# Adding both expert rows of a token to the residual by accumulating DMA transfers at the end of a two-layer encoder trunk

## The chip, the cores and the metric

One Trainium2 chip, one core. The metric is the device time of one execution in microseconds (us); lower is better. Three runs of the kernel before took 2085.07, 2086.82 and 2087.65 us, median 2086.82.

## What is computed

An encoder trunk of two layers on 1024 tokens of 1024 channels, all in float32. Each layer is a token mixer (a spatial-gating one in layer 0, a pooling one in layer 1) and a mixture of experts, each added to the residual; one RMSNorm ends it. The change touches only the last two steps: the sum over a token's two experts and the final norm.

```
for i in range(DEPTH):
    h = rmsnorm(x, norm_mix_g[i])
    x = x + (sgu_mixer(h, ...) if i % 2 == 0 else pool_mixer(h, ...))
    h = rmsnorm(x, norm_ffn_g[i])
    x = x + hierarchical_moe(h, ...)
return rmsnorm(x, final_norm_g)

def hierarchical_moe(h, ...):
    ...
    yb = expert_block(...)          # silu(x w_gate) * (x w_up), then w_down, blocks of 128 rows
    y_sorted = yb.reshape(n_blocks * EXPERT_BLOCK, d)[dest]
    out = segment_sum(y_sorted * w_sorted[:, None], tok, num_segments=n_tok)
```

## The kernel before

The program is written engine by engine, in one function, `encoder_trunk`, with five blocks (SyncE from L279, GpSimd from L484, TensorE from L621, ScalarE from L1041, VectorE from L1443). The order on each engine is the order of the code, and semaphores that are waited for by number tie the engines together. Matrix products in float32 are made of three products of a high and a low part: ScalarE copies a weight tile to `w_hi`, VectorE makes `w_lo`, and TensorE multiplies.

The residual `x_res` stays in SBUF as 8 tiles of 128 tokens by 1024 channels (512 KiB each). The experts work in items: GpSimd gathers 128 rows of the normed input, TensorE makes the three expert products of the item, ScalarE scales the rows by the token's gate (`weighted_rows`, L1272) and GpSimd scatters them with an indirect transfer to `y_rows[L]` in HBM (`scatter_rows`, L567). There, token n's two weighted rows stand at 2n and 2n + 1, so that a tile of 128 tokens has 1 MiB in 128 pieces of 8 KiB. Each scatter counts 16 on the semaphore `scattered`.

What follows the last scatter of layer 1 is the closing step. In the kernel before:

- SyncE waits for all scatters (L429) and then issues the loads of `y_rows[1]`, two rows per token, in the order of tiles: four tiles of 1 MiB into `comb` (L435), three into `closing`, that is the weight ring `raw` and the tile `vbias` (L437), and the last as two transfers of 512 KiB into `spatial` and `sbias` (L439, L440). All nine go out without a wait between them.
- Tiles 1, 3, 5 and 6 (`PE_TILES`) are summed by TensorE (`add_rows`, L1017): matmuls by an identity put the residual tile and the two rows into a pair of PSUM banks, the residual part ahead of the loads. ScalarE copies the two banks back into `x_res` (L1101).
- Tiles 0, 2, 4 and 7 (`DVE_TILES`) are summed by VectorE (`add`, L1468): upper row + lower row (L1474), then the residual + that (L1476).
- For each tile in order, ScalarE squares it with a sum along the row (L1053) and takes the root (L1058), VectorE takes the reciprocal (L1450) and scales the tile by it and by the gain (L1454, into `hn`), and SyncE stores it to the output (L480, 512 KiB).

VectorE's order there is written out by hand in `step_of` (L2057): which tile it adds and which it norms, in turn.

Of the kernel before, what the change touches and what calls it, by code (L numbers as in the profile page):

```python
# [18 lines left out]
P = 128  # L19
D = 1024  # L20
SEQ = 1024
TT = SEQ // P
# [17 lines left out]
PE_TILES, PE_PAIR = (1, 3, 5, 6), (0, 6, 2, 4)  # L40
DVE_TILES = (0, 2, 4, 7)
BLK = P
LISTED = SEQ
BPE = LISTED // BLK
EXTRA = 2 * SEQ // BLK
# [16 lines left out]
def encoder_trunk(nc, A, out):  # L62
    ctx = ExitStack()
    with ctx:
# [3 lines left out]
        def sems(phase, names, arrays):  # L68

            def one(n):  # L70
                return ctx.enter_context(nc.semaphore(f"{phase}_{n}"))
            made = {n: one(n) for n in names} | {n: [one(f"{n}{i}") for i in range(k)] for n, k in arrays.items()}
            return namedtuple("Sems", made)(**made)
# [61 lines left out]
        def pair_rows(L, t):  # L135
            if L == 0 or t < COMBS:
                two = comb[t % COMBS]
                return two[:, 0, :], two[:, 1, :]
            if t < TT - 1:
                return closing[t - COMBS][:, 0, :], closing[t - COMBS][:, 1, :]  # L140
            return spatial[:, :], sbias[:, :]

        def pair_landed(L, t):
            if L == 0:
                return g.comb[t % COMBS], 16 * (t // COMBS + 1)
            if t < COMBS:
                return g.comb[t], 16 * (TT // COMBS + 1)
            return g.rows_in[t - COMBS], 32 + (32 if t == TT - 1 else 16)
        x_hi = a_hi[:, 0:2, :].rearrange("p a (k t) -> p (a k) t", t=P)
        x_lo = a_lo[:, 0:2, :].rearrange("p a (k t) -> p (a k) t", t=P)  # L150
        x1_hi = a_hi[:, 3:5, :].rearrange("p a (k t) -> p (a k) t", t=P)
# [67 lines left out]
        def fold_group(a, y, at):  # L219
# [18 lines left out]

        g = sems("g", ["consts", "cast", "init", "lists_ready", "gain_first", "gain_ready", "small",
                       "eps", "sq", "std", "rstd", "waited", "hn", "t_full", "t_hi", "t_lo", "out_stored", "last_dn",  # L240
                       "pe_summed", "pe_added",
                       "fold_raw", "fold_left", "fold_hi", "fold_lo", "fold_full", "fold_out", "fold_stored"],
                 {"rows_in": HT, "comb": COMBS})
        RINGS = ["hi", "lo", "used"]
        s = sems("sgu", RINGS + ["full", "ev_act", "ev_dve", "v_sq", "v_gelu", "v_chain", "v_std",
                                 "v_scaled", "gated", "y_hi", "y_lo"],
                 {"raw": RING})
        q = sems("pool", RINGS + ["full", "ev_act", "ev_dve", "chain", "d_ready", "d_hi", "d_lo"],
                 {"raw": RING})
        ROUTE = ["rw_ready", "x_t", "lg_full", "lg_read", "slots", "slot_oh", "ids_full", "first", "w_full", "tab", "weighted",  # L250
                 "exps", "g_shifted", "e_shifted", "chosen", "ranked", "placed", "listed", "small", "second", "rows", "row_full", "table",
                 "xc_act", "xc_dve", "summed"]
# [27 lines left out]
        def _(sp):  # L280
# [58 lines left out]
            def moe(L, next_weights):  # L339
# [88 lines left out]

                sp.wait_ge(M.scattered, 16 * n)  # L429
                yv = y_rows[L].rearrange("(t p k) d -> p t k d", p=P, k=2)  # L430
                for t in range(TT):
                    if t >= COMBS and L == 0:
                        sp.wait_ge(M.added, t - COMBS + 1)
                    if L == 0 or t < COMBS:
                        sp.dma_start(comb[t % COMBS], yv[:, t, :, :]).then_inc(g.comb[t % COMBS], 16)  # L435
                    elif t < TT - 1:
                        sp.dma_start(closing[t - COMBS], yv[:, t, :, :]).then_inc(g.rows_in[t - COMBS], 16)  # L437
                    else:
                        sp.dma_start(spatial[:, :], yv[:, t, 0, :]).then_inc(g.rows_in[t - COMBS], 16)  # L439
                        sp.dma_start(sbias[:, :], yv[:, t, 1, :]).then_inc(g.rows_in[t - COMBS], 16)  # L440
                return n

            def pool_in(u):
                kc = u % PV
                sp.wait_ge(q.lo, u + 1)
                sp.dma_start(raw[:, u % RING, :], A["b_w_in"][0, kc * P:(kc + 1) * P, :]).then_inc(q.raw[u % RING], 16)

            def pool_first(n):

# [10 lines left out]
            def pool_out(hf, base):  # L460

                for r in range(PO):
                    sp.wait_ge(q.lo, base + r + 1)
                    slot = (base + r) % RING
                    sp.dma_start(raw[:, slot, :], folded[r * P:(r + 1) * P, :]).then_inc(q.raw[slot], 16)
                    if hf and r == RING - 1:
                        sp.wait_ge(q.d_lo, HALVES * KC)
                        for j in range(GU):
                            first_gu(1, j)
# [15 lines left out]
        def _(pool):  # L485
# [26 lines left out]
            def moe(L):  # L512
# [54 lines left out]
                def scatter_rows(i, meta, rows):  # L567
                    pool.wait_ge(M.y_out, 2 * (i + 1))
                    waited()
                    pool.indirect_dma_start(  # L570
                        out=y_rows[L][:, :],
                        out_offset=bass.IndirectOffsetOnAxis(ap=meta[:, 1:2], axis=0),
                        in_=rows.rearrange("p n f -> p (n f)"), in_offset=None,
                        bounds_check=2 * SEQ - 1, oob_is_err=False).then_inc(M.scattered, 16)
# [37 lines left out]
                scatter(n - 3)  # L612
                scatter_rows(n - 2, meta_s, y_sb)
                scatter_rows(n - 1, meta_g, end_y)

            moe(0)
            load_gain(3, A["norm_ffn_g"][1])
            moe(1)


        @block.tensor  # L621
        def _(pe):
# [355 lines left out]
            for hf in range(HALVES):  # L978
# [33 lines left out]
                        project(kc, (2, 3), True)  # L1012
                for kc in range(RING if hf else 0, KC):
                    project(kc, range(HT), True)
            n = moe(1, lambda k: pe.wait_ge(q.ev_dve, BANKS + k + 1))

            def add_rows(b, first, last, rows):  # L1017
                for c in range(2):
                    done = pe.matmul(bank[b + c][:, :], ident, rows[:, c * 512:(c + 1) * 512], start=first, stop=last)
                return done  # L1020

            for b, t in zip(PE_PAIR, PE_TILES):
                if b == 2:
                    pe.wait_ge(m[1].y_out, 2 * (n - 1))
                if b == 4:
                    pe.wait_ge(m[1].y_out, 2 * n)
                add_rows(b, True, False, x_res[:, t, :])
            for i, (b, t) in enumerate(zip(PE_PAIR, PE_TILES)):
                landed, count = pair_landed(1, t)
                upper, lower = pair_rows(1, t)  # L1030
                pe.wait_ge(landed, count)
                add_rows(b, False, False, upper)
                add_rows(b, False, True, lower).then_inc(g.pe_summed, 1)

# [5 lines left out]
        def _(act):  # L1042
            def copy(dst, src):
                return nc.scalar.activation(dst, src, ACT.Copy)  # L1044

            def split(M, slot_raw, slot, src, loads, used):
                act.wait_ge(M.raw[slot_raw], 16 * loads)
                act.wait_ge(M.used, used)
                copy(w_hi[:, slot, :], src).then_inc(M.hi, 1)

# [43 lines left out]
            def norm_added(L, n, h, base, t):  # L1094

                at = base + t
                if L == 1 and at in PE_TILES:
                    i = PE_TILES.index(at)
                    act.wait_ge(g.pe_summed, i + 1)
                    for c in range(2):  # L1100
                        copy(x_res[:, at, c * 512:(c + 1) * 512], bank[PE_PAIR[i] + c][:, :]).then_inc(g.pe_added, 1)  # L1101
                    act.wait_ge(g.pe_added, 2 * i + 2)
                elif L == 1:
                    act.wait_ge(m[L].added, DVE_TILES.index(at) + 1)
                else:
                    act.wait_ge(m[L].added, at + 1)
                st = n - 8 if L == 1 else 0
                square(h, base, t, st)
                root(n, t, st)
# [251 lines left out]

            act.sem_inc(q.ev_act, BANKS)
            def unit(u):
                split(q, u % RING, u % RING, raw[:, u % RING, :], u // RING + 1, u + 1)

            def v_banks(hf, banks=range(BANKS)):
                for c in banks:
# [76 lines left out]
        def _(dve):  # L1444
# [12 lines left out]
            def normed_tile(n, h, base, t, st=0):  # L1457
                inverse(n, t, st)
                scaled_tile(n, h, base, t, st)
# [8 lines left out]
            def add(L, t):  # L1468

                M = m[L]  # L1470
                upper, lower = pair_rows(L, t)
                landed, count = pair_landed(L, t)
                dve.wait_ge(landed, count)
                nc.vector.tensor_tensor(upper, upper, lower, ALU.add).then_inc(rt.summed, 1)  # L1474
                dve.wait_ge(rt.summed, t + 1 if L == 0 else TT + DVE_TILES.index(t) + 1)
                nc.vector.tensor_tensor(x_res[:, t, :], x_res[:, t, :], upper, ALU.add).then_inc(M.added, 1)  # L1476
# [577 lines left out]
            moe(1)  # L2054

            dve.wait_ge(g.gain_ready, 16 * 4)
            for step_of in ((0, None), (2, 0), (None, 1), (4, 2), (None, 3), (None, 4), (7, 5), (None, 6), (None, 7)):  # L2057
                adding, norming = step_of
                if adding is not None:
                    add(1, adding)  # L2060
                if norming is not None:
                    normed_tile(8 + norming // HT, norming // HT, norming // HT * HT, norming % HT, norming // HT)


# [58 lines left out]
```

## Time and profile before

| | |
|---|---|
| runs (us) | 2085.07, 2086.82, 2087.65; median 2086.82 |
| the profiled execution | 2087.47 us, of which the span from first to last instruction is 2085.8 us |
| TensorE busy | 97% of the span |
| VectorE, ScalarE, GpSimd busy | 76%, 65%, 14% |
| moved by DMA | 559.38 MB, mean 268 GB/s |
| TensorE's granted clock | 0.982 of full speed, mean |

The span begins with the first instruction and ends with the last one; the execution's own time is 1.67 us longer. Busy shares are averages over the whole span. The closing step is only its last 34 us, so views of that stretch are read apart. Times in the rows are in us from the span's start, unless marked ns.

### The profile page before, as it was taken

Reading aid. Unit: us, or ns where it says so; the run is one execution under the profiler, and the core shown is the slowest. Engines: PE = TensorE matmul, PEld = TensorE weight load, DVE = VectorE, ACT = ScalarE, POOL = GpSimd, SP = SyncE. Lnnn points to the kernel's source line nnn. Section 1 sums busy time; section 2 is a strip of 40 time slices with the busy share of each in tenths; the row PEclk is TensorE's granted clock in tenths of the full one; section 3 lists DMA queues with packets and bytes.
Section 4 is the critical chain, followed back from the end, with each engine's and each line's share of the span. In section 5 each row is a group of like instructions: output and inputs, shape, how many; then the busy total and the mean of one; then the engine's idle time right before and its main releaser. Section 6 shows DMA issues by size and latency. Waiting matters only on the chain.

```text
span 2085.8 us, 31896 instructions
## 1 busy us (share of the span) xinstructions
PE 2024.6 (97%) x9663; PEld 1679.1 (81%) x9663; DVE 1576.8 (76%) x1933; ACT 1363.4 (65%) x1744; POOL 298.9 (14%) x343
## 2 busy tenths in 40 slices
PE   8999999999999999999999989998899999999996
PEld 6888788888878888888888868887688888888883
DVE  4334453336579999999999986867899999999995
ACT  4442244433447888888888874325588888888884
POOL 1000000000001222222222100000133222222210
PEclk9999999999999999999999989998899999999998
DMA  7322223332439999999999984243799999999996
GB/s 277 101 92 77 83 63 121 95 100 104 159 136 358 373 380 381 385 387 373 380 377 388 392 317 149 91 152 132 273 345 379 379 383 383 375 380 385 395 370 260
DMA packets 163754, 559.38 MB, mean 268 GB/s; under 512 B 28472, under 2 KB 29728, under 8 KB 161648
## 3 DMA queue, kind: packets, MB, share of 16 engines
q1 hardware_dynamic: 138960, 510.72, 64.7%
q0 software_dynamic: 22416, 39.30, 5.3%
q10 hardware_dynamic: 2320, 8.62, 1.1%
q8 instruction: 33, 0.54, 0.1%
q14 instruction: 25, 0.20, 0.0%
HBM read 541.21 MB, written 51.97 MB: 284 GB/s over the span
## 4 chain that ended last, share of the span: by engine, by line
PE 87%; DVE 7%; DMA 3%; ACT 2%; issue 1%; SPq 0%; ACTq 0%; POOLq 0%; DVEq 0%
PE bank L625 27%; PE bank L627 27%; PE bank L626 27%; PE bank L868 3%; PE bank L906 1%; PE bank L705 1%; DVE big L1454 1%; DMA big<-in_w_up 1%; DVE w_lo L1446 1%; DVE big L1758 1%; DVE bank L1754 1%; PE bank L639 1%; PE bank L746 1%; DMA big<-y_rows 1%; ACT big L1053 1%
## 5 line engine op out<-in xcount | busy, mean ns | idle before, releaser
L625 PE MATMUL bank<-w_hi,a_hi 128*128 128x512 f32 x1944 | 772.1, 397 | 6.8 <-DVE a_lo L1446 2.5
L627 PE MATMUL bank<-w_hi,a_lo 128*128 128x512 f32 x1944 | 759.8, 391 | 0.0
L626 PE MATMUL bank<-w_lo,a_hi 128*128 128x512 f32 x1944 | 757.4, 390 | 0.0
L1446 DVE TENSOR_TENSOR w_lo<-raw,w_hi 128x1024 fp32r<-128x1024 f32 x372 | 454.6, 1226 | 345.8 <-ACT w_hi L1044 321.1
L1044 ACT ACTIVATE w_hi<-raw 128x1024 fp32r<-128x1024 f32 x372 | 392.8, 1060 | 452.6 <-PE bank L627 436.4
L1446 DVE TENSOR_TENSOR w_lo<-big,w_hi 128x1024 fp32r<-128x1024 f32 x530 | 620.1, 1220 | 26.7 <-ACT w_hi L1044 21.8
L1044 ACT ACTIVATE w_hi<-big 128x1024 fp32r<-128x1024 f32 x530 | 549.3, 1064 | 107.9 <-PE bank L627 107.8
L625 PEld LDWEIGHTS bank<-w_hi,a_hi 128*128 128x128 f32 x1944 | 366.4, 188 | 81.2 <-issue 4.2
L627 PEld LDWEIGHTS bank<-w_hi,a_lo 128*128 128x128 f32 x1944 | 365.4, 188 | 78.8
L626 PEld LDWEIGHTS bank<-w_lo,a_hi 128*128 128x128 f32 x1944 | 366.1, 188 | 72.5
L1446 DVE TENSOR_TENSOR a_lo<-bank,a_hi 128x512 fp32r<-128x512 f32 x211 | 137.8, 684 | 32.6 <-ACT a_hi L1044 32.6
L625 PE MATMUL bank<-a_hi,w_hi 128*128 128x512 f32 x384 | 150.1, 391 | 0.0
L626 PE MATMUL bank<-a_lo,w_hi 128*128 128x512 f32 x384 | 149.7, 390 | 0.0
L627 PE MATMUL bank<-a_hi,w_lo 128*128 128x512 f32 x384 | 149.6, 390 | 0.0
L1044 ACT ACTIVATE a_hi<-bank 128x512 fp32r<-128x512 f32 x211 | 116.5, 594 | 25.1 <-PE bank L868 18.8
L570 POOL DMA_INDIRECT y_rows<-big,metas x65 | 64.9, 999 | 312.7 <-ACT big L1274 275.8
L625 PE MATMUL bank<-w_hi,y_hi 128*128 128x512 f32 x256 | 102.1, 399 | 5.0 <-DVE y_lo L1446 2.5
L626 PE MATMUL bank<-w_lo,y_hi 128*128 128x512 f32 x256 | 100.7, 393 | 0.0
L627 PE MATMUL bank<-w_hi,y_lo 128*128 128x512 f32 x256 | 100.6, 393 | 0.0
L563 POOL COPY metas<-tab 128x3 int32 (+1 forms) x63 | 39.2, 623 | 322.0 <-DMA y_rows<-big,metas 322.0
L625 PEld LDWEIGHTS bank<-a_hi,w_hi 128*128 128x128 f32 x384 | 72.3, 188 | 15.4 <-issue 0.4
L627 PEld LDWEIGHTS bank<-a_hi,w_lo 128*128 128x128 f32 x384 | 72.3, 188 | 15.2
(222 smaller groups left out, 1715.9 us busy)
## 6 DMA issues: line engine op xcount, KB each, us to landing
big<-in_w_gate SPq DMA_DIRECT2D x260, 512.0 KB, 5.4
big<-in_w_up SPq DMA_DIRECT2D x254, 512.0 KB, 5.6
raw<-in_w_down SPq DMA_DIRECT2D x244, 512.0 KB, 5.5
raw<-in_a_w_in SPq DMA_DIRECT2D x64, 512.0 KB, 3.9
raw<-in_a_w_out SPq DMA_DIRECT2D x32, 512.0 KB, 3.3
big<-y_rows SPq DMA_DIRECT2D x12, 1024.0 KB, 7.2
big<-in_w_down SPq DMA_DIRECT2D x16, 512.0 KB, 5.7
raw<-in_b_w_in SPq DMA_DIRECT2D x16, 512.0 KB, 4.0
```

The costliest lines, as they stand in the source:

```text
L563: nc.gpsimd.tensor_copy(meta_s[:, 0:3], item_meta(i)).then_inc(M.meta_s, 1)
L570: pool.indirect_dma_start(out=y_rows[L][:, :], out_offset=bass.IndirectOffsetOnAxis(ap=meta[:, 1:2], axis=0), in_=rows.rearrange("p n f -> ...
L625: pe.matmul(dst, left_hi, right_hi, start=first, stop=False)
L626: pe.matmul(dst, left_hi, right_lo, start=False, stop=False)
L627: return pe.matmul(dst, left_lo, right_hi, start=False, stop=last)
L639: last = pe.transpose(bank[k][:, t * P:(t + 1) * P], hn[h][:, t, k * P:(k + 1) * P], ident)
L705: last = pe.matmul(bank[b][:, 0:LGC], xt[L][t][:, k * P:(k + 1) * P], router[:, k, :], start=k == 0, stop=k == KC - 1)
L746: last = pe.matmul(bank[c % nb][:, t * P:(t + 1) * P], v_all[:, t, c * P:(c + 1) * P], w_s[:, c * P * HEADS // SGU, :], start=True, stop=True)
L868: last = pe.transpose(bank[4 + k // 4][:, k % 4 * P:(k % 4 + 1) * P], rows[:, k // 2, k % 2, :], ident)
L906: last = pe.transpose(bank[6][:, k * P:(k + 1) * P], cols_of[:, k, :], ident)
L1044: return nc.scalar.activation(dst, src, ACT.Copy)
L1446: return nc.vector.tensor_tensor(dst, src, f32(hi), ALU.subtract)
```

## The change

The loads of `y_rows[1]` and the sums on TensorE, ScalarE and VectorE are gone. GpSimd, after its own last scatter has landed, issues 16 transfers from `y_rows[1]` to `x_res` with `accum_op=ALU.add`: the transfer adds what it reads to what stands at its destination. For each tile there are two, one with the upper and one with the lower row of each token (128 pieces of 4 KiB, 8 KiB apart in HBM). They go in fours: the upper rows of tiles 0 to 3, the lower rows of tiles 0 to 3, then the same of tiles 4 to 7. A tile's lower rows wait for its upper rows; the upper rows of tile t + 4 wait for the lower rows of tile t, with which they share a semaphore (`closing`, four of them). ScalarE waits for a tile's second transfer before the square. To have semaphores for this, the pooling mixer's weight ring counts on with those of the first mixer (`s.raw` in place of `q.raw`).

```
+CLOSE = 4
...
+        def closing_sum(t):
+            return g.closing[t % CLOSE], 32 * (t // CLOSE + 1)
...
-                for t in range(TT):
+                for t in range(TT if L == 0 else 0):
...
-                sp.dma_start(raw[:, u % RING, :], A["b_w_in"][0, kc * P:(kc + 1) * P, :]).then_inc(q.raw[u % RING], 16)
+                sp.dma_start(raw[:, u % RING, :], A["b_w_in"][0, kc * P:(kc + 1) * P, :]).then_inc(s.raw[u % RING], 16)
...
+            def add_rows(t, k):
+                landed, count = closing_sum(t)
+                if k or count > 32:
+                    pool.wait_ge(landed, count - 16 if k else count - 32)
+                pool.dma_start(x_res[:, t, :], y_rows[1].rearrange("(t p k) d -> p t k d", p=P, k=2)[:, t, k, :],
+                               accum_op=ALU.add).then_inc(landed, 16)
...
-            moe(1)
+            n = moe(1)
+            pool.wait_ge(m[1].scattered, 16 * n)
+            pool.sem_inc(g.waited, 1)
+            for t in range(TT):
+                add_rows(t, 0)
+                if t % CLOSE == CLOSE - 1:
+                    for o in range(t - CLOSE + 1, t + 1):
+                        add_rows(o, 1)
...
-            n = moe(1, lambda k: pe.wait_ge(q.ev_dve, BANKS + k + 1))
-
-            def add_rows(b, first, last, rows):
-                for c in range(2):
-                    done = pe.matmul(bank[b + c][:, :], ident, rows[:, c * 512:(c + 1) * 512], start=first, stop=last)
-                return done
...
+            moe(1, lambda k: pe.wait_ge(q.ev_dve, BANKS + k + 1))
...
-                if L == 1 and at in PE_TILES:
...
+                if L == 1:
+                    act.wait_ge(*closing_sum(at))
                 else:
                     act.wait_ge(m[L].added, at + 1)
...
-            for step_of in ((0, None), (2, 0), (None, 1), (4, 2), (None, 3), (None, 4), (7, 5), (None, 6), (None, 7)):
-                adding, norming = step_of
-                if adding is not None:
-                    add(1, adding)
-                if norming is not None:
-                    normed_tile(8 + norming // HT, norming // HT, norming // HT * HT, norming % HT, norming // HT)
+            for t in range(TT):
+                normed_tile(8 + t // HT, t // HT, t // HT * HT, t % HT, t // HT)
```

GpSimd's program before ends with the last two items' scatters, the second of which (L570) ends the experts of layer 1:

```order
L563 COPY metas<-tab 128x3
L564 REGISTER_ALU
L568 REGISTER_ALU [waits moe1_meta_s]
L570 DMA y_rows<-big,metas 2048x1024 [waits moe1_y_out]
L568 ISA
L570 DMA y_rows<-big,metas 2048x1024 [waits moe1_y_out]
L64 UNCONDITIONAL_BRANCH
```

After the change the same place goes on (the lines are those of the changed code, where L571 is the scatter and L622 the accumulating transfer):

```order
L571 DMA y_rows<-big,metas 2048x1024 [waits moe1_y_out]
L628 REGISTER_ALU
L622 DMA x_res<-y_rows 128x1024 [waits moe1_scattered]
L622 DMA x_res<-y_rows 128x1024 x3
L622 DMA x_res<-y_rows 128x1024 [waits g_closing0]
L622 DMA x_res<-y_rows 128x1024 [waits g_closing1]
L622 DMA x_res<-y_rows 128x1024 [waits g_closing2]
L622 DMA x_res<-y_rows 128x1024 [waits g_closing3]
```

Four transfers have no wait between them; the last four rows come twice more, with the next numbers of the same four semaphores. On SyncE's queue the place ahead of the stores before the change (L435 to L440 are the loads, L480 the stores):

```order
L429 ISA
L435 DMA big<-y_rows 128x2048 [waits moe1_scattered]
L435 DMA big<-y_rows 128x2048 x3
L437 DMA raw<-y_rows 128x2048 x2
L437 DMA vbias<-y_rows 128x2048
L439 DMA spatial<-y_rows 128x1024
L440 DMA sbias<-y_rows 128x1024
L480 DMA out<-big 128x1024 [waits g_hn] x8
L64 UNCONDITIONAL_BRANCH [waits g_out_stored]
```

and after it (L352 is the last expert's weight load, L481 the store):

```order
L352 ISA
L352 DMA big<-in_w_down 128x1024
L430 ISA
L481 DMA out<-big 128x1024 [waits g_hn,moe1_scattered]
L481 DMA out<-big 128x1024 [waits g_hn] x7
L65 UNCONDITIONAL_BRANCH [waits g_out_stored]
```

The nine loads have gone from SyncE's queue, and the stores stand right behind the wait for the scatters.

## Rows read from the trace of the kernel before

**Rows 1.** The page, its head, parts 1 and 4: span, busy time, chain by engine.

```profile
span 2085.8 us, 31896 instructions
...
PE 2024.6 (97%) x9663; PEld 1679.1 (81%) x9663; DVE 1576.8 (76%) x1933; ACT 1363.4 (65%) x1744; POOL 298.9 (14%) x343
...
PE 87%; DVE 7%; DMA 3%; ACT 2%; issue 1%; SPq 0%; ACTq 0%; POOLq 0%; DVEq 0%
```

**Rows 2.** Chain of waits, 2044 to 2090 us: start, length (us), what.

```profile
2048.72 3.24 DMA y_rows<-big,metas
...
2052.35 6.93 DMA big<-y_rows
...
2059.32 5.37 PE bank L1019 x8
...
2069.99 1.22 DVE x_res L1476
...
2075.40 1.19 DVE spatial L1474
2076.61 1.23 DVE x_res L1476
...
2080.73 1.28 DVE big L1454
```

**Rows 3.** By stretch: busy PE, PEld, DVE, ACT, POOL; granted clock, DMA share, GB/s.

```profile
2054.00:2064.00 10.00, 4.68 (x7) 2.08 (x8) 4.63 (x4) 1.44 (x3) 0.00 (x0) 0.66 1.01 424
2064.00:2076.00 12.00, 10.86 (x26) 4.47 (x24) 10.11 (x14) 10.25 (x21) 0.00 (x0) 1.00 0.99 377
2076.00:2082.00 6.00, 0.39 (x1) 0.00 (x0) 5.86 (x8) 3.86 (x8) 0.00 (x0) 0.81 1.03 422
```

**Rows 4.** DMA, 2050 to 2086 us: queue total, and an issue to its landing.

```profile
q1 hardware_dynamic: 2448, 12.58, 87.4%
...
sbias<-y_rows SPq DMA_DIRECT2D x1, 512.0 KB, 19.3
```

**Rows 5.** Instructions by line and shape, 2046 to 2086 us: busy us, mean ns.

```profile
L1019 PE MATMUL bank<-big,cf 128*128 128x512 f32 x16 | 8.8, 710 | 5.9 <-DMA big<-y_rows 5.9
...
L1019 PE MATMUL bank<-x_res,cf 128*128 128x512 f32 x16 | 7.0, 592 | 0.0
L1044 ACT ACTIVATE x_res<-bank 128x512 f32<-128x512 f32 x8 | 4.3, 591 | 4.9 <-PE bank L1019 4.9
L1019 PE MATMUL bank<-raw,cf 128*128 128x512 f32 x8 | 3.7, 605 | 1.1 <-DMA raw<-y_rows 1.1
...
L1019 PE MATMUL bank<-vbias,cf 128*128 128x512 f32 x8 | 3.6, 592 | 0.0
...
L1474 DVE TENSOR_TENSOR big<-big 128x1024 f32<-128x1024 f32 x2 | 2.5, 1226 | 14.7 <-DMA big<-y_rows 14.7
L1476 DVE TENSOR_TENSOR x_res<-x_res,big 128x1024 f32<-128x1024 f32 x2 | 2.4, 1224 | 0.1
```

**Rows 6.** GpSimd's instructions by line, whole span: busy us, mean ns.

```profile
L570 POOL DMA_INDIRECT y_rows<-big,metas x65 | 64.9, 999 | 312.7 <-ACT big L1274 275.8 <-issue 36.8
...
L492 POOL DMA_DIRECT2D gain<-in_norm_mix_g x1 | 0.6, 586 | 0.7 <-POOL metas L563 0.7
```

**Rows 7.** DMA, 2048 to 2052.2 us in 40 slices: GB/s.

```profile
GB/s 0 0 0 0 0 0 0 0 0 0 0 0 0 0 0 0 0 0 0 0 0 273 390 429 429 351 468 429 196 430 273 156 429 0 0 0 0 0 0 0
```

**Rows 8.** Instructions in order of time, 2051.9 to 2090 us: start, length.

```profile
2056.02 0.44 SPq L440 DMA_DIRECT2D sbias<-y_rows  x1
...
2078.92 1.04 ACT L1053 ACTIVATE big<-x_res 128x1024 f32<-128x1024 f32 x1
...
2080.73 1.28 DVE L1454 SCALAR_TENSOR_TENSOR big<-x_res,cols,gain 128x1024 f32<-128x1024 f32 x1
```

**Rows 9.** GpSimd's plain 512 KiB loads (L492), whole span: issue to landing.

```profile
DMA to landing us min/median/max: 4.4/7.5/8.1
```

More of the change, by code:

```diff
@@ L240, in encoder_trunk @@
                        "eps", "sq", "std", "rstd", "waited", "hn", "t_full", "t_hi", "t_lo", "out_stored", "last_dn",
-                       "pe_summed", "pe_added",
                        "fold_raw", "fold_left", "fold_hi", "fold_lo", "fold_full", "fold_out", "fold_stored"],
-                 {"rows_in": HT, "comb": COMBS})
+                 {"rows_in": HT, "comb": COMBS, "closing": CLOSE})
         RINGS = ["hi", "lo", "used"]
@@ L247, in encoder_trunk @@
                  {"raw": RING})
-        q = sems("pool", RINGS + ["full", "ev_act", "ev_dve", "chain", "d_ready", "d_hi", "d_lo"],
-                 {"raw": RING})
+        q = sems("pool", RINGS + ["full", "ev_act", "ev_dve", "chain", "d_ready", "d_hi", "d_lo"], {})
         ROUTE = ["rw_ready", "x_t", "lg_full", "lg_read", "slots", "slot_oh", "ids_full", "first", "w_full", "tab", "weighted",
@@ L464, in pool_out @@
                     slot = (base + r) % RING
-                    sp.dma_start(raw[:, slot, :], folded[r * P:(r + 1) * P, :]).then_inc(q.raw[slot], 16)
+                    sp.dma_start(raw[:, slot, :], folded[r * P:(r + 1) * P, :]).then_inc(s.raw[slot], 16)
                     if hf and r == RING - 1:
@@ L614, in moe @@
                 scatter_rows(n - 1, meta_g, end_y)
+                return n
+            def add_rows(t, k):
[4 more added lines that the diff above has]
+                               accum_op=ALU.add).then_inc(landed, 16)
             moe(0)
             load_gain(3, A["norm_ffn_g"][1])
-            moe(1)
+            n = moe(1)
[6 more added lines that the diff above has]
+                        add_rows(o, 1)
         @block.tensor
@@ L1014, in _ @@
                     project(kc, range(HT), True)
-            n = moe(1, lambda k: pe.wait_ge(q.ev_dve, BANKS + k + 1))
-            def add_rows(b, first, last, rows):
-                for c in range(2):
-                    done = pe.matmul(bank[b + c][:, :], ident, rows[:, c * 512:(c + 1) * 512], start=first, stop=last)
-                return done
[L1022 to L1033, printed above, removed]
+            moe(1, lambda k: pe.wait_ge(q.ev_dve, BANKS + k + 1))
         Q_V = HALVES * BF
@@ L1046, in split @@
             def split(M, slot_raw, slot, src, loads, used):
-                act.wait_ge(M.raw[slot_raw], 16 * loads)
+                act.wait_ge(s.raw[slot_raw], 16 * loads)
                 act.wait_ge(M.used, used)
@@ L1096, in norm_added @@
                 at = base + t
-                if L == 1 and at in PE_TILES:
[L1098 to L1104, printed above, removed]
+                if L == 1:
+                    act.wait_ge(*closing_sum(at))
                 else:
@@ L1363, in unit @@
             def unit(u):
-                split(q, u % RING, u % RING, raw[:, u % RING, :], u // RING + 1, u + 1)
+                split(q, u % RING, u % RING, raw[:, u % RING, :], HALVES * SU // RING + u // RING + 1, u + 1)
             def v_banks(hf, banks=range(BANKS)):
```

## The prediction

> **What bounds the kernel now.** The page first: PE is busy for 97% of the span and holds 87% of the chain that ended last [rows 1]. The change does not touch that part. Everything it edits stands behind the last expert's scatter, so I read the end of the chain of waits next [rows 2]: the last scatter to y_rows goes out at 2048.72 us and has landed 3.24 us later, at 2051.96; then comes a load of y_rows, a sum by TensorE, and a string of VectorE pieces up to 2080.73 + 1.28 = 2082.01; the span ends at 2085.8. So the stretch at stake is 34 us, 1.6% of the time.
>
> By the chain alone the end seems to belong to TensorE and VectorE, whose sums the change removes. The table by stretch says otherwise [rows 3]: from 2054 to 2064 us the DMA share is 1.01, from 2064 to 2076 it is 0.99 and from 2076 to 2082 it is 1.03. The 16 DMA engines are full all the way, at 424 GB/s where only loads run. What passes through them is 8 MiB of expert rows in and 4 MiB of results out: 12.58 MB on the hardware queue, 87.4% of all engines' time over 2050 to 2086 [rows 4]. At 424 GB/s that is 12.58 / 0.424 = 29.7 us out of the 33.8 us between the scatter's landing and the end. **The tail is bound by transfers**, and the sums by TensorE and VectorE lie for the most part beside them.
>
> I call a *copy* what one 512 KiB transfer (524,288 bytes) takes of the full engines: 0.524 / 0.424 = 1.24 us.
>
> **The change, part by part.**
>
> *Removed.* TensorE loses 48 matmuls (16 + 16 + 8 + 8, 23 us of busy time), VectorE eight additions of 1.22 us (9.8 us), ScalarE eight evictions of 0.59 us [rows 5]. TensorE is past its last expert product there, so its share is worth nothing by itself. VectorE's share is on the chain (its additions are the pieces at 2069.99, 2075.40 and 2076.61) [rows 2], but a tile's sum in the old form could not end before its rows had landed, and the last rows landed 19.3 us after their issue at 2056.0 [rows 4, 8], at 2075.3. After that landing the old kernel still needed 10.5 us; the new one needs, after its last sum has landed, one tile's square, root and scaling and one store. That is a gain of at most a few us, and it is contained in the sum below, which builds the new tail from its start. SyncE's nine issues of loads go too; they ran ahead of the transfers.
>
> *Added.* Sixteen accumulating transfers of 512 KiB on GpSimd's queue, two per tile, and nothing else that moves data. The order of instructions shows that the first four wait for the last scatter alone, and each later one for the transfer four places before it. So four are in flight at most. GpSimd's own share is its issue: 0.59 us for a plain 512 KiB transfer, 1.0 us for an indirect one [rows 6]. Sixteen of these are 9 to 16 us beside a tail of more than 30: hidden, unless one costs above 2.9 us (47 / 16, see the sum). Behind its waits stands only its own next transfer. ScalarE waits for a tile's second transfer, VectorE for ScalarE, SyncE's store for VectorE, all in the order of tiles.
>
> *The price of an add* is what no row here shows, since no transfer of the kernel before accumulates. The bounds: below, one copy, 1.24 us, if reading the residual along with the rows costs no time; 16 × 1.24 = 19.8 us in all. Above, three copies, 59.5 us, if the read of the rows, the read of the residual and the write each take a copy's time after one another. A copy is one read and one write of its bytes; an accumulating transfer is two reads and one write. I take **two copies**, 2.48 us, between the ends: the engines are already full with one read and one write per byte [rows 3], and if read and write sides run side by side, the side with two streams sets the pace. 16 × 2.48 = 39.7 us. The Trainium skill (page "Collectives: The Full Stack", section "The bandwidth ceiling: the fold count and why AG ≠ RS ≠ AR") speaks against this change in the same sense: a sum done in the DMA path is slow because it needs two source reads on one read ring, with 62.28 against 32.35 GB/s, a ratio of 1.93; by this estimate the sixteen would take 38.3 us and the time would come out 1.4 us lower. No run of this case shows it yet.
>
> *The sum*, from the scatter's landing at 2051.96 [rows 2]:
> - issue and first packet: 1.5 us. The last scatter's packets start in the 22nd of 40 slices of 2048 to 2052.2 [rows 7], at 2050.2, 1.5 us after GpSimd began it.
> - sixteen adds: 39.7 us.
> - stores that pass before the last add has landed: a tile's sum lands about every 2.5 us, the store follows some 4 us later, so the stores of the first six tiles go between the adds: 6 × 1.24 = 7.4 us.
> - from the last packet to the semaphore: 0.5 us (2051.47 to 2051.96) [rows 7, 2].
> - the last tile: square, reading of its sum, root, reciprocal and scaling, as now from 2078.92 to 2082.01, 3.1 us [rows 8].
> - the last store: from 2082.01 to the end at 2085.78, 3.8 us.
>
> 2051.96 + 1.5 + 39.7 + 7.4 + 0.5 + 3.1 + 3.8 = 2108.0, against 2085.8: **22 us longer**. The profiled execution took 2087.47 us, so it would become 2109.6; the median of the three runs shown, 2086.82, lies 0.65 below it. I forecast 2109.
>
> The renamed semaphores of the weight ring (the same four for both mixers, with a count that goes on) move no instruction; I cost them at nothing, and a miscount there would show as a wait in the mixer, far from the tail.
>
> **The rivals.**
>
> *Adds for the price of a copy: not slower.* If the second read is free, the sum becomes 2051.96 + 1.5 + 19.8 + 5.0 (four stores pass before) + 0.5 + 3.1 + 3.8 = 2085.7: no change, 2087. For it: HBM sees the same bytes as before, and only the read of x_res in SBUF is new. Against it: the engines have no idle share left that could hide a second read [rows 3]. It decides as long as an add costs under 1.2 copies (16 × 0.2 × 1.24 = 4.0 us). Here the Trainium skill ("DMA: Bandwidth & Descriptors", section "SDMA does more than copy") has the adding units inline with the data stream, which read alone would make this the outcome. A gain above 0.2% isn't in it: 29.7 us of copies, with 1.5 us before them and some 2 us after, end 33 us after the scatter's landing, under 1 us sooner than now.
>
> *A wait takes the place of the bandwidth.* Each transfer waits for the one four before it, four rounds in all. GpSimd's 512 KiB loads landed after 4.4 us at the least and 7.5 in the median [rows 9]. With adds at a copy's price but 7.5 us per round, the adds take 30 us instead of 19.8, in part beside the stores: 5 to 10 us longer, 2092 to 2097. It decides only where four adds are shorter than a round; at two copies they are 9.9 us, so it would be covered. The same band holds an add of one and a half copies (29.8 us, some 10 longer).
>
> *Three copies or more.* The three streams of an add run one after another: 59.5 instead of 39.7 us, 42 longer, 2129. For it: nothing in the trace; against it: a copy's read and write evidently fit together within 424 GB/s.
>
> *Transfers one at a time*, or GpSimd adding by itself, so that the change doesn't do what it says: the order shows sixteen transfers and four of them without a wait for one another. I give it nothing of its own; its time lies in the band above.
>
> **How the numbers follow.** Two copies (1.7 to 2.3, from 16 to 28 us longer, 2103 to 2115): 0.60. Copy's price: 0.13. Wait-bound or about one and a half copies (2092 to 2102): 0.10. Dearer than 2.3 copies: 0.17, of which 0.07 beyond 2130. A difference of 0.2%, 4.2 us, is about what a measurement of this kernel can tell from no change. Slower: 0.60 + 0.10 + 0.17 = 0.87. The copy's price gives 0.11 for within 0.2% and 0.02 for faster. The range from 2092 to 2130 leaves out the copy's price (0.13) and 0.07 above, 0.20 together.
>
> **What would show it.** Right: accumulating transfers that land about 2.5 us apart while the DMA share stays near 1, moved bytes per us about half of 424 GB/s where only adds run, the last of them near 2100, VectorE idle between its eight scalings, and TensorE silent after 2047. The copy's price would show 1.24 us apart and a last landing near 2079. A wait-bound tail would show a DMA share well under 1 in gaps between rounds of four, and GpSimd waiting with the engines empty. Three copies would show 3.7 us apart. I am wrong if the share is full and the landings are not near 2.5 us apart, or if the time differs by what happens before 2048 us.

## The result, and the profile after

The changed kernel takes 2110.52 us (median of four runs, 2107.61 to 2113.22); the kernel before, on the same chip, 2087.24 us (four runs, 2085.07 to 2088.31). The ratio is 1.0113 with a 95% interval of 1.0101 to 1.0125: **1.1% slower, 23 us**. The profiled execution took 2110.97 us.

The page, its head and part 1, of the changed kernel, against [rows 1]:

```profile
span 2108.8 us, 31793 instructions
...
PE 2002.9 (95%) x9615; PEld 1671.3 (79%) x9615; DVE 1567.2 (74%) x1925; ACT 1360.0 (64%) x1736; POOL 313.7 (15%) x359
```

TensorE has lost its 48 matmuls and VectorE its eight additions, and yet the span has grown by 23.0 us. The chain of waits, 2044 to 2110 us (start, length, what), shows what holds the end now; [rows 2] is the same view of before:

```profile
2049.23 3.27 DMA y_rows<-big,metas
...
2053.21 1.18 POOL x_res L622 x2
2054.39 10.42 DMA x_res<-y_rows
2064.82 0.28 issue
2065.10 9.66 DMA x_res<-y_rows
...
2075.22 13.64 DMA x_res<-y_rows
...
2093.06 9.70 DMA x_res<-y_rows
2102.76 0.02 issue
2102.78 1.16 ACT big L1051 x2
...
2104.49 1.28 DVE big L1446
```

From 2054 to 2103 us the chain is one accumulating transfer behind another, with only GpSimd's issues between them. No engine that sums or norms stands in it until the last tile. The scatter landed at 2052.50, 0.5 us later than before, so nothing ahead of the closing step explains the time. The table by stretch (busy PE, PEld, DVE, ACT, POOL; granted clock, DMA share, GB/s), against [rows 3]:

```profile
2054.00:2064.00 10.00, 0.00 (x0) 0.00 (x0) 0.00 (x0) 0.00 (x0) 4.48 (x6) 0.50 0.95 164
2064.00:2076.00 12.00, 0.00 (x0) 0.00 (x0) 2.90 (x4) 4.07 (x9) 4.17 (x5) 0.50 1.06 210
2076.00:2088.00 12.00, 0.00 (x0) 0.00 (x0) 2.89 (x4) 1.71 (x4) 2.61 (x4) 0.50 1.06 273
2088.00:2100.00 12.00, 0.00 (x0) 0.00 (x0) 2.49 (x4) 2.92 (x7) 1.70 (x2) 0.50 1.06 231
```

The DMA engines are as full as before (share 0.95 to 1.06), but they move 210 GB/s where almost only adds run, against 424 in [rows 3]. TensorE is silent. The DMA view, 2040 to 2110 us, prices it by queue (packets, MB, share of 16 engines' time):

```profile
q0 software_dynamic: 2592, 9.32, 65.4%
q1 hardware_dynamic: 1152, 4.19, 15.3%
...
x_res<-y_rows POOLq DMA_DIRECT2D x16, 512.0 KB, 10.7
out<-big SPq DMA_DIRECT2D x8, 512.0 KB, 6.8
```

Eight stores take 0.153 × 70 = 10.7 us, 1.34 us each: near a copy's price. GpSimd's queue (the adds, and 0.93 MB of scatters) takes 0.654 × 70 = 45.8 us; less 0.93 / 0.424 = 2.2 us for the scatters that is 2.7 us for each add, by a share that reads up to 1.06. GpSimd's timeline gives the rhythm, since each issue but the first four follows the landing it waits for by some 0.3 us:

```profile
2053.21 3.58 POOL L622 DMA_DIRECT2D x_res<-y_rows  x4 [3.01 <-DMA y_rows<-big,metas]
2059.17 0.83 POOL L622 DMA_DIRECT2D x_res<-y_rows  x1 [2.38 <-DMA x_res<-y_rows]
...
2067.56 0.85 POOL L622 DMA_DIRECT2D x_res<-y_rows  x1 [1.62 <-DMA x_res<-y_rows]
2070.02 0.84 POOL L622 DMA_DIRECT2D x_res<-y_rows  x1 [1.60 <-DMA x_res<-y_rows]
2072.58 0.85 POOL L622 DMA_DIRECT2D x_res<-y_rows  x1 [1.72 <-DMA x_res<-y_rows]
...
2085.34 0.85 POOL L622 DMA_DIRECT2D x_res<-y_rows  x1 [2.97 <-DMA x_res<-y_rows]
2089.14 0.84 POOL L622 DMA_DIRECT2D x_res<-y_rows  x1 [2.95 <-DMA x_res<-y_rows]
2093.06 0.85 POOL L622 DMA_DIRECT2D x_res<-y_rows  x1 [3.07 <-DMA x_res<-y_rows]
```

Landings are 2.46 and 2.56 us apart where no store passes, and 3.8 to 3.9 with a store between.

### The profile page after: what moved, and what is told of

It reads as the page before. It is cut to its first block, busy times and chain, and to the rows that moved or that the text cites. A ratio compares the mean times of both kernels' runs of the same rounds, so it can differ in the third digit from the quotient of the medians.

```text
span 2108.8 us, 31793 instructions
## 1 busy us (share of the span) xinstructions
PE 2002.9 (95%) x9615; PEld 1671.3 (79%) x9615; DVE 1567.2 (74%) x1925; ACT 1360.0 (64%) x1736; POOL 313.7 (15%) x359
## 3 DMA queue, kind: packets, MB, share of 16 engines
HBM read 541.21 MB, written 51.97 MB: 281 GB/s over the span
## 4 chain that ended last, share of the span: by engine, by line
PE 89%; DVE 5%; DMA 3%; ACT 1%; issue 1%; POOL 0%; ACTq 0%; DVEq 0%; POOLq 0%
PE bank L641 27%; PE bank L643 27%; PE bank L642 27%; PE bank L884 3%; DMA x_res<-y_rows 2%; PE bank L721 2%; PE bank L922 1%; DVE w_lo L1438 1%; PE bank L655 1%; PE bank L762 1%; ACT big L1051 1%; DVE big L1750 0%; DVE bank L1746 0%; DVE x_res L1785 0%; DVE big L1446 0%
## 5 line engine op out<-in xcount | busy, mean ns | idle before, releaser
L571 POOL DMA_INDIRECT y_rows<-big,metas x65 | 64.9, 998 | 312.7 <-ACT big L1266 275.8
```

Of the source, the lines that this page charges most:

```text
L571: pool.indirect_dma_start(out=y_rows[L][:, :], out_offset=bass.IndirectOffsetOnAxis(ap=meta[:, 1:2], axis=0), in_=rows.rearrange("p n f -> ...
```

## Experiments

The theory is that an add costs two copies of the full DMA engines. The rivals put the loss into GpSimd's queue (its issues, its waits in fours), into the form of the source (4 KiB pieces out of HBM), or into an adder that handles so many elements per second. Diffs are against the changed kernel, except for the kernel without sums; `...` marks what is left out of them.

**The same transfers without the add** (plain writes).

```
-                pool.dma_start(x_res[:, t, :], y_rows[1].rearrange("(t p k) d -> p t k d", p=P, k=2)[:, t, k, :],
-                               accum_op=ALU.add).then_inc(landed, 16)
+                pool.dma_start(x_res[:, t, :], y_rows[1].rearrange("(t p k) d -> p t k d", p=P, k=2)[:, t, k, :]).then_inc(landed, 16)
```

> The changed kernel with its sixteen transfers as plain ones: same queue, same waits, same pieces, no accumulation. It leaves out the sum: the residual and the upper rows are overwritten. Theory (an add costs the DMA engines two copies of 1.24 us): each transfer falls to one copy, 19.8 us instead of 39.7, the time to 2086 to 2091, about that of the kernel before. Rival (GpSimd's issue, its waits in rounds of four or the 4 KiB pieces set the pace): unchanged, 2108 to 2112.

Measured: 2090.89 us (ten runs), ratio 1.0024 [1.0014, 1.0033] to the kernel before. Queue, order and waits are the same, so the accumulation alone is worth the rest. Each taken against its own runs of the kernel before, that is 23.3 − 4.4 = 18.9 us, 1.18 us per transfer. GpSimd's timeline of this kernel:

```profile
2061.06 0.53 POOL L622 DMA_DIRECT2D x_res<-y_rows  x1 [0.74 <-DMA x_res<-y_rows]
2062.35 0.53 POOL L622 DMA_DIRECT2D x_res<-y_rows  x1 [0.76 <-DMA x_res<-y_rows]
2063.61 0.53 POOL L622 DMA_DIRECT2D x_res<-y_rows  x1 [0.73 <-DMA x_res<-y_rows]
```

and its table by stretch:

```profile
2054.00:2064.00 10.00, 0.00 (x0) 0.00 (x0) 0.30 (x2) 1.88 (x4) 3.09 (x7) 0.50 0.97 346
2064.00:2076.00 12.00, 0.00 (x0) 0.00 (x0) 5.31 (x7) 3.67 (x9) 2.78 (x6) 0.50 1.01 387
```

Landings are 1.26 to 1.29 us apart, half of the distance above, at nearly twice the bytes per us. The rival of waits and issues falls. The 4.4 us left over the kernel before come with what else the change brought (GpSimd's queue, its waits, pieces of 4 KiB in place of 8); these were not separated. Its first ten us move 346 GB/s where the nine loads moved 424 [rows 3], which is (424 − 346) × 10 / 424 = 1.8 us of them; the rest was not traced further.

**Half of the adds** (upper rows written plainly, lower rows accumulated).

```
-                pool.dma_start(x_res[:, t, :], y_rows[1].rearrange("(t p k) d -> p t k d", p=P, k=2)[:, t, k, :],
-                               accum_op=ALU.add).then_inc(landed, 16)
+                rows = y_rows[1].rearrange("(t p k) d -> p t k d", p=P, k=2)[:, t, k, :]
+                if k:
+                    pool.dma_start(x_res[:, t, :], rows, accum_op=ALU.add).then_inc(landed, 16)
+                else:
+                    pool.dma_start(x_res[:, t, :], rows).then_inc(landed, 16)
```

> Only the lower rows accumulate; the upper rows are plain transfers over the residual, which is left out of the sum. Theory: eight of the sixteen fall from two copies to one, 8 x 1.24 = 9.9 us off, 2099 to 2102, halfway between the two kernels. Rival (waits or issue): unchanged, 2108 to 2112; rival (a fixed dear step once any transfer accumulates): near 2110 too.

Measured: 2100.56 us, ratio 1.0069 [1.0052, 1.0086]. In the same set of runs that is 9.7 us above no adds, 1.21 us for each of eight. The cost grows with the number of adds, as the theory says.

**Two in flight** in place of four.

```
-CLOSE = 4
+CLOSE = 2
```

> Two transfers in flight instead of four. Theory: the engines set the pace as long as two transfers cover one transfer's issue and landing, some 5.3 us alone (0.84 issue, 1.5 to the first packet, 2.5 of packets, 0.5 to the semaphore), so 2.65 instead of 2.48 each: 2 to 7 us longer, 2112 to 2118. Rival (rounds of waits set the pace, 10 us from issue to landing each): eight rounds instead of four, some 40 us longer, 2150.

Measured: 2122.66 us, ratio 1.0169 [1.0152, 1.0186]: a **miss**. It is 12 us above the change where 2 to 7 were expected; the rival at 2150 is farther off still. The table by stretch:

```profile
2064.00:2076.00 12.00, 0.00 (x0) 0.00 (x0) 2.90 (x4) 2.88 (x6) 3.36 (x4) 0.50 0.98 192
2076.00:2088.00 12.00, 0.00 (x0) 0.00 (x0) 1.48 (x3) 2.88 (x6) 2.55 (x3) 0.50 1.01 206
```

With two, the wait decides after all: fewer bytes pass, although the DMA share still reads near 1. A share near 1 is therefore no proof by itself that the engines could not do more; it takes the bytes beside it.

**One in flight** (`CLOSE = 1`), which measures one round alone.

> One accumulating transfer in flight. It measures a transfer's whole loop by itself: issue to landing some 5.5 us (the first with two in flight) and 0.28 us to the next issue. Theory: 16 x 5.8 = 93 us for the adds, with the stores hidden in the gaps, 2153 to 2160. Rival (two in flight were slow for another reason than this loop, such as bytes that one alone moves faster): a loop under 4.5 us, 2130 to 2140.

Measured: 2160.15 us in a single run, just past the upper edge. One transfer by itself takes this long from issue to landing (the view of the tile x_res):

```profile
DMA to landing us min/median/max: 5.3/5.8/6.4
```

The table by stretch:

```profile
2054.00:2100.00 46.00, 0.00 (x0) 0.00 (x0) 4.34 (x6) 4.33 (x9) 6.51 (x8) 0.50 0.60 120
```

The engines are busy for 0.60 of the time. A round is 5.8 + 0.28 = 6.1 us. Two adds (5.0) don't fill it, four (9.9) do. With two in flight this gives 8 × 1.1 = 9 us of the 12; I had taken 5.3 us for the round. With two in flight six stores pass among the adds, not four (six scalings have ended by 2104.0, the last add lands at 2116.6). At a copy each that would be 2.5 us of the other 3, which is an estimate: no run shows it by itself.

**Eight in flight**, so that all upper rows go out with no wait between them.

```
-CLOSE = 4
+CLOSE = 8
...
```

(The loads of layer 0 count on other semaphores, to have eight free.)

> Eight transfers in flight, all upper rows, then all lower rows; the first layer's loads count on another semaphore for it. Theory: the same bytes at the same rate, no change from four in flight, 2107 to 2113. Rival (rounds of waits): two rounds instead of four, 10 to 20 us shorter, 2090 to 2100.

Measured: 2109.53 us, ratio 1.0108 [1.0091, 1.0125], the change's own time. So four in flight lose nothing to their waits.

**The source in SBUF** in place of HBM (`bu`, a buffer of 128 partitions that is read a tile's width at a time).

```
-                pool.dma_start(x_res[:, t, :], y_rows[1].rearrange("(t p k) d -> p t k d", p=P, k=2)[:, t, k, :],
+                pool.dma_start(x_res[:, t, :], bu[:, t * D:(t + 1) * D],
                                accum_op=ALU.add).then_inc(landed, 16)
```

> The sixteen transfers accumulate from a tile in SBUF instead of from HBM; the expert rows are left out of the sum, and HBM is not read in the closing step. Theory (the second read counts, wherever the operands lie): 2107 to 2113, as the changed kernel. Rival (the rows' 4 KiB pieces in HBM, or HBM's latency, are what makes an add dear): adds nearer to one copy, 2090 to 2100.

Measured: 2108.81 us, ratio 1.0109 [1.0092, 1.0126]. The table by stretch:

```profile
2054.00:2064.00 10.00, 0.00 (x0) 0.00 (x0) 0.00 (x0) 0.00 (x0) 2.98 (x5) 0.50 1.06 198
2064.00:2076.00 12.00, 0.00 (x0) 0.00 (x0) 4.51 (x7) 5.78 (x12) 3.78 (x5) 0.50 1.06 214
```

The first stretch has no store in it (the first goes out at 2069.2): 198 GB/s, where the adds out of HBM moved 210. From SBUF an add is a little dearer (0.524 / 0.198 = 2.65 us), so HBM does not set the price. The pieces are 4 KiB here as well, one per partition. The kernel without the add shows that such pieces alone are not dear; whether an add's extra goes by the piece or by the byte, no run here tells.

**Twice the elements in the same bytes.** Two kernels add cleared SBUF tiles to each other, as bfloat16 and as float32.

```
-                pool.dma_start(x_res[:, t, :], y_rows[1].rearrange("(t p k) d -> p t k d", p=P, k=2)[:, t, k, :],
+                at = t % CLOSE
+                pool.dma_start(bu[:, at * D:(at + 1) * D].bitcast(BF16), bu[:, (CLOSE + at) * D:(CLOSE + at + 1) * D].bitcast(BF16),
                                accum_op=ALU.add).then_inc(landed, 16)
...
+            pool.wait_ge(g.init, 3)
...
+            nc.vector.memset(bu[:, :], 0.0).then_inc(g.init, 1)
```

> The sixteen transfers accumulate within SBUF between zeroed tiles read as bfloat16: the same 512 KiB each, twice the elements; the expert rows are left out of the result, and VectorE clears 4 MiB ahead of it. Theory (bytes read by the engines set the price): landings 2.5 to 2.8 us apart, as in the float32 twin. Rival (an adder that takes so many elements a second sets it): 5 to 5.6 us apart, some 40 us longer than the twin.

> The float32 twin of the bfloat16 run, the same tiles and waits; the expert rows are left out of the result. Both theories: landings 2.5 to 2.8 us apart, as with the accumulation from SBUF into the residual.

Measured, a single run each: 2111.88 and 2111.56 us. By stretch, before the first store, bfloat16:

```profile
2056.00:2066.00 10.00, 0.00 (x0) 0.00 (x0) 0.00 (x0) 0.00 (x0) 3.59 (x5) 0.50 1.07 199
```

and float32:

```profile
2056.00:2066.00 10.00, 0.00 (x0) 0.00 (x0) 0.00 (x0) 0.00 (x0) 3.27 (x4) 0.50 1.08 200
```

Twice the elements cost nothing more (landings 2.6 to 2.8 us apart in both); a limit on elements per second falls.

**The kernel before without any sum** (diff against that kernel: TensorE's `add_rows`, ScalarE's evictions and VectorE's `add` of layer 1 are gone, and ScalarE squares once the rows have landed).

```
-                    act.wait_ge(m[L].added, DVE_TILES.index(at) + 1)
+                    act.wait_ge(*pair_landed(1, at))
```

> The kernel before with its loads and stores as they are, but no sums on TensorE, ScalarE or VectorE: each tile is normed once its rows have landed; the expert rows are left out of the result. Theory (the tail is bound by 12.6 MB of transfers, the sums lie beside them): 0 to 3 us below the kernel before, 2084 to 2087. Rival (VectorE's and TensorE's sums on the chain are the bound, as the chain of waits reads): the removed pieces on the chain come off, 6 to 10 us, 2077 to 2081.

Measured: 2085.8 us (twelve runs), ratio 0.9997 [0.9988, 1.0006]. Its chain of waits:

```profile
2054.21 19.39 DMA sbias<-y_rows
...
2073.62 1.16 ACT big L1035 x2
...
2075.33 1.28 DVE big L1430
```

and its table by stretch:

```profile
2054.00:2064.00 10.00, 0.00 (x0) 0.00 (x0) 4.53 (x8) 5.78 (x12) 0.00 (x0) 0.50 1.01 428
2064.00:2076.00 12.00, 0.00 (x0) 0.00 (x0) 6.44 (x9) 5.77 (x12) 0.00 (x0) 0.50 0.96 367
2076.00:2082.00 6.00, 0.00 (x0) 0.00 (x0) 0.61 (x1) 0.00 (x0) 0.00 (x0) 0.50 1.03 421
```

The last load lands 19.4 us after its issue, as before (19.3, [rows 4]). VectorE has finished its last scaling at 2076.6, and yet the engines go on at 421 GB/s to 2082: stores that had queued up behind the loads (they land 12.7 us after their issue in the median, against 6.3 before). What the change set out to remove was worth nothing that can be measured; by the interval, 2.5 us at the most.

**Half of the tiles each way** (tiles 0, 2, 4, 7 by eight accumulating transfers, tiles 1, 3, 5, 6 loaded and summed by TensorE as before).

```
-                for t in range(TT if L == 0 else 0):
+                for t in (range(TT) if L == 0 else PE_TILES):
...
+            for k in range(2):
+                for t in DVE_TILES:
+                    add_rows(t, k)
```

> Complete output. Tiles 0, 2, 4 and 7 by eight accumulating transfers, tiles 1, 3, 5 and 6 loaded by SyncE and summed by TensorE as in the kernel before; VectorE only scales. Theory (the engines' time is what counts): 8 x 2.48 + 8 x 1.24 + 8 x 1.24 = 39.7 us of full engines, where the kernel before has 29.7 and the changed one 49.6, so about halfway, 2095 to 2101. Rival (the two queues run beside each other and VectorE's nine us of sums were the bound): 2083 to 2088.

Measured: 2099.02 us, ratio 1.0058 [1.0042, 1.0075]: between the two, nearly in the middle. By stretch:

```profile
2054.00:2064.00 10.00, 6.74 (x10) 2.92 (x11) 0.00 (x0) 0.00 (x0) 2.50 (x3) 0.66 1.00 319
2064.00:2076.00 12.00, 10.50 (x24) 4.00 (x22) 0.00 (x0) 0.00 (x0) 2.77 (x4) 1.00 1.05 271
...
2088.00:2100.00 12.00, 0.00 (x0) 0.00 (x0) 4.91 (x7) 5.27 (x12) 0.00 (x0) 0.50 0.59 238
```

and its chain of waits:

```profile
2064.46 13.46 DMA x_res<-y_rows
...
2077.95 1.16 ACT big L1067 x2
...
2090.59 1.16 ACT big L1067 x2
```

The time is where the theory has it, but not for its reason alone. The norms go in the order of tiles, and tile 0's second add lands only at 2077.92. TensorE's tiles were summed by then (0.06 us of TensorE after 2076), but no store goes out before 2081. From there ScalarE holds the chain up to 2092, and the DMA share falls to 0.59 (the span ends at 2098.0). Other mixtures, or another order of the tiles, were not run.

The trace of each run also gives the closing step without what varies ahead of it, from the last scatter's landing to the end of the span (one execution each):

| kernel | us |
|---|---|
| before; without the sums | 33.8; 34.0 |
| sixteen transfers with no adds; eight adds; sixteen (the change) | 37.5; 47.0; 56.3 |
| eight in flight; two; one | 56.1; 68.2; 105.1 |
| source in SBUF | 57.0 |
| half of the tiles each way | 45.8 |

From none to sixteen adds it grows by 18.8 us, 1.18 us for each, as by the medians.

No version that computes the whole output beat the kernel before, and the kernel without sums shows that moving the sums alone can't.

## Why the prediction was right, and where it was off

**What bounds the tail.** Right: transfers. The kernel without sums moves at 428 GB/s and ends no sooner.

**The price of an add.** Two copies, 2.48 us, taken between 1.24 and three copies. Measured: landings 2.46 to 2.6 us apart without a store; 2.5 us each over the last four (2092.78 to 2102.76); 1.18 to 1.21 us more than the same transfer without the add. The Trainium skill (page "Collectives: The Full Stack", section "The bandwidth ceiling: the fold count and why AG ≠ RS ≠ AR") blames two source reads for a ratio of 1.93; here it is 424 / 210 = 2.0, so the ratio agrees, outside collectives; whether its reason does, these runs do not separate. The Trainium skill (page "DMA: Bandwidth & Descriptors", section "SDMA does more than copy") has the adding units inline with the data stream; that the addition is then free, as the rival of the copy's price had it, no run bears out: each add costs about 1.2 us beyond the plain transfer. The profile's page counts 541.21 MB read from HBM before and after, and the 9.32 MB of GpSimd's queue are the rows (16 × 0.524 = 8.39) and the scatters: the residual, which lies in SBUF, is in neither count.

What is shown is that the extra cost goes with each accumulating transfer, with the source in HBM as in SBUF and for both types, and not with the queue. Why is not shown: a second read that sets the pace, an adder that is limited in bytes per second, and an extra time for each 4 KiB piece give the same time in all these kernels. Every add here had 512 KiB in 128 such pieces.

**The sum.** From the scatter's landing to the end 56.0 us were predicted and 56.3 measured, but the terms were off and cancelled, so that the total is nearer than the reasoning earned:

| term | predicted | measured |
|---|---|---|
| scatter landed to first add landed | 1.5 + 2.48 + 0.5 = 4.5 | 2052.50 to 2058.9: 6.4 |
| fifteen more adds, and the stores between | 37.2 + 7.4 = 44.6 | 2058.9 to 2102.76: 43.9 |
| last tile | 3.1 | to 2105.77: 3.0 |
| last store to the end | 3.8 | to 2108.8: 3.0 |

(2058.9 is the fifth issue at 2059.17, less 0.28 us.) The first adds begin slowly. The DMA view, 2048 to 2060 us in 40 slices of 0.3 us:

```profile
GB/s 27 0 0 0 0 0 0 0 0 341 410 369 300 68 0 0 0 0 0 0 0 0 68 68 55 82 109 205 191 218 218 218 205 178 191 218 150 164 205 137
```

The packets start at 2054.6, 2.1 us after the landing where 1.5 was taken. The 1.5 us were read from GpSimd's issue on, and that issue starts only at 2053.21, 0.7 us after the landing; the sum left this out. Then the packets run at 55 to 109 GB/s for 1.5 us before they reach 200. This slow start wasn't foreseen. It is not peculiar to the adding: the plain transfers too begin at 178 to 314 GB/s for some 4 us before they reach 400, while from SBUF the first add lands 4.8 us after its issue instead of 5.7. Why rows out of HBM begin slowly is open. Against it, four stores pass between the adds, at 1.3 us each (the four issues spaced 3.8 to 3.9), not six; the others come for the most part after the last add. The sum had a tile's sum land every 2.5 us, but with the transfers in fours they land in two bursts: ScalarE starts on tiles 0 to 3 between 2069.75 and 2077.46 and on tiles 4 to 7 only from 2094.93. The last store took 0.8 us less.

**The waits.** Four in flight suffice, as said (eight change nothing), and GpSimd's issue of 0.85 us stays hidden behind a landing every 2.5 us. But the wait was not far off: at two in flight the kernel is 12 us longer. The round of 7.5 us that I read from GpSimd's plain loads [rows 9] was a round among other traffic; an accumulating transfer alone takes 5.8, and a plain one alone was not run.

**The removed sums.** "A few us at most" was right, and zero by the measurement (−0.3‰, interval −1.2 to +0.6‰). **The copy's price**, the rival on the other side, did not come about: no add cost a copy. The kernel without accumulation, whose transfers do, took 2090.89, 4 us above the 2087 that I gave it.

**What was to be seen.** Landings 2.5 us apart, a share near 1, half of 424 GB/s, the last landing near 2100 (2102.8), VectorE idle between eight scalings, TensorE silent after 2047: all are there.

## What to carry to other kernels

Where a stretch already runs at the DMA engines' full rate, an accumulating transfer in place of a load doubles that load's price (2.5 us against 1.24 for 512 KiB in pieces of 4 KiB here; other sizes were not run), and taking sums off engines that lie beside the transfers gives nothing back. Before moving work into DMA, read the share and the bytes per us of that very stretch, not who stands in the chain of waits: the chain named TensorE and VectorE, and removing their sums altogether changed nothing. Count the rounds too: an accumulating transfer alone lands after 5.8 us, so two in flight left the engines short of work.

## What the runs showed of the hardware beyond that

- GpSimd needs 0.83 to 0.85 us to issue nearly every accumulating transfer and 0.53 us for the same one without the add.
- Accumulating from SBUF into SBUF is no cheaper than from HBM: 198 against 210 GB/s where only adds run.
- bfloat16 and float32 adds cost the same per byte (199 and 200 GB/s), so a bfloat16 tile has its adds at twice the elements per us.
- A DMA share near 1 did not mean that no more could pass: with two in flight it read 0.98 to 1.01 at 192 to 206 GB/s, stores included, with four 1.06 at 210 to 273. Why is open.
